# Banded attention with three buffers for P, turned one step later, its scaling shared by VectorE and ScalarE

## The diff under test

A third buffer for P is added. An item is turned in step s+3 in place of s+2, up to step 60; step 61 turns two items, and from there on the order is that of before. With it the products with the values, and the copies of their output, come one step later, but for the last ones. The exponential of item n waits for the turn of item n-3. P of odd items is scaled by ScalarE, that of even ones still by VectorE. Beside this, three of four semaphore increments in `lo` are dropped.

```diff
@@ layer
-        sb("before_keys", [P, 432], ctx=A2k)
+        es.append(sb("es2", [P, 296], ctx=A2k))
+        sb("before_keys", [P, 136], ctx=A2k)
...
@@ lo
-                nc.gpsimd.tensor_tensor(wl[U.slot][:, q], raw[U.slot][:, q], wh[U.slot][:, q].bitcast(F32),
-                                        ALU.subtract).then_inc(w_lo if x == 3 else w_part, 1)
+                last = nc.gpsimd.tensor_tensor(wl[U.slot][:, q], raw[U.slot][:, q], wh[U.slot][:, q].bitcast(F32),
+                                               ALU.subtract)
+            last.then_inc(w_lo, 1)
...
@@ swa_exp_act, swa_scale_dve, swa_turn_pe
-            if n >= 2:
-                act.wait_ge(tp_full, SWA_RB + n - 1)
-            nc.scalar.activation(es[h][:, 0:b], u[h][:, 0:b], ACT.Exp, bias=mx[:, m:m + 1], scale=-1.0,
+            if n >= 3:
+                act.wait_ge(tp_full, SWA_RB + n - 2)
+            nc.scalar.activation(es[n % 3][:, 0:b], u[h][:, 0:b], ACT.Exp, bias=mx[:, m:m + 1], scale=-1.0,
...
-            ps = es[n % 2][:, 0:swa_width(n % 16 // 2)]
+            ps = es[n % 3][:, 0:swa_width(n % 16 // 2)]
             v.wait_ge(sum_inv, ITEMS + n + 1)
-            nc.vector.tensor_scalar(ps, ps, rinv[:, n % 4:n % 4 + 1], None, ALU.mult).then_inc(p_scaled, 1)
+            nc.vector.tensor_scalar(ps, ps, rinv[:, n % 4:n % 4 + 1], None, ALU.mult).then_inc(s_scaled[0], 1)
+
+        def swa_scale_act(act, n):
+
+            ps = es[n % 3][:, 0:swa_width(n % 16 // 2)]
+            act.wait_ge(sum_inv, ITEMS + n + 1)
+            nc.scalar.activation(ps, ps, ACT.Copy, scale=rinv[:, n % 4:n % 4 + 1]).then_inc(s_scaled[1], 1)
...
-            pe.wait_ge(p_scaled, ITEMS + n + 1)
-            round_fill(pe, Round(SWA_RB + n), [es[n % 2][:, c:c + P] for c in swa_slices(n % 16 // 2)])
+            pe.wait_ge(s_scaled[n % 2], n // 2 + 1)
+            round_fill(pe, Round(SWA_RB + n), [es[n % 3][:, c:c + P] for c in swa_slices(n % 16 // 2)])
...
+        def swa_turns_at(s):
+
+            if s == STEPS - 6:
+                return s - 3, s - 2
+            return range(max(s - 3, 0), s - 2) if s < STEPS - 6 else range(s - 2, min(s - 1, ITEMS))
...
@@ swa_outs_at
-            return ((s - 8) // 4 * 2 + s % 4,) if 8 <= s < STEPS - 3 and s % 4 < 2 else ()
+            return ((s - 9) // 4 * 2 + s % 4 - 1,) if 9 <= s < STEPS - 3 and s % 4 in (1, 2) else ()
...
@@ swa_pe
-                if 0 <= s - 2 < ITEMS:
-                    swa_turn_pe(pe, s - 2)
+                for n in swa_turns_at(s):
+                    swa_turn_pe(pe, n)
                 if s < ITEMS:
                     swa_scores_pe(pe, s)
-                if s >= 7 and s % 4 == 3:
-                    swa_values_pe(pe, (s - 7) // 2)
-                    swa_values_pe(pe, (s - 7) // 2 + 1)
+                if s >= 8 and s % 4 == 0 and s < STEPS - 3:
+                    swa_values_pe(pe, (s - 8) // 2)
+                    swa_values_pe(pe, (s - 8) // 2 + 1)
+                if s == STEPS - 4:
+                    swa_values_pe(pe, GROUPS - 4)
+                    swa_values_pe(pe, GROUPS - 3)
...
@@ swa_act
-                if 0 <= s - 2 < ITEMS:
-                    swa_turned_act(act, s - 2)
+                if 0 <= s - 1 < ITEMS and s % 2 == 0:
+                    swa_scale_act(act, s - 1)
+                for n in swa_turns_at(s):
+                    swa_turned_act(act, n)
...
@@ swa_dve
                     inv_dve(v, ITEMS + s - 1)
-                    swa_scale_dve(v, s - 1)
+                    if s % 2:
+                        swa_scale_dve(v, s - 1)
...
-                if 0 <= s - 2 < ITEMS:
-                    swa_turned_dve(v, s - 2)
+                for n in swa_turns_at(s):
+                    swa_turned_dve(v, n)
```

More of the change, by code:

```diff
@@ L404, in layer @@
         raw_full = [sem(f"raw_full{s}") for s in range(2)]
-        w_hi, w_lo, w_part, w_half = sem("w_hi"), sem("w_lo"), sem("w_part"), sem("w_half")
+        w_hi, w_lo, w_half = sem("w_hi"), sem("w_lo"), sem("w_half")
+        s_scaled = [sem(f"s_scaled{h}") for h in range(2)]
         gemm_done = sem("gemm_done")
@@ L427, in layer @@
         sink_set = sem("sink_set")
-        sig_done, sig_out = sem("sig_done"), sem("sig_out")
+        sig_out = sem("sig_out")
         rope_sh, rope_mv, rope_a, rope_b = sem("rope_sh"), sem("rope_mv"), sem("rope_a"), sem("rope_b")
```

## The program it belongs to

```python
def sink_softmax(s, sinks_gr):
    sk = sinks_gr.astype(jnp.float32)[:, :, None]
    m = jnp.maximum(jnp.max(s, axis=-1, keepdims=True), sk)
    e = jnp.exp(s - m)
    return e / (jnp.sum(e, axis=-1, keepdims=True) + jnp.exp(sk - m))

def swa_band(q, k, v, k_meta, v_meta, sinks):
    ...
    s_meta = jnp.einsum('bcqgrd,bmgd->bcqgrm', qc, k_meta).astype(jnp.float32) * scale
    s_band = jnp.einsum('bcqgrd,bckgd->bcqgrk', qc, kb).astype(jnp.float32) * scale
    ...
    p = sink_softmax(jnp.concatenate([s_meta, s_band], axis=-1), sinks.reshape(G, R)).astype(v.dtype)
    o = (jnp.einsum('bcqgrm,bmgd->bcqgrd', p[..., :M], v_meta)
         + jnp.einsum('bcqgrk,bckgd->bcqgrd', p[..., M:], vb))
```

## The kernel as it stood

| | before |
|---|---|
| median of 3 executions | 1669.53 us (1668.62 to 1670.07) |
| profiled execution, own time | 1671.1 us |
| its span in the profile | 1669.3 us |
| TensorE matmuls busy | 1645.3 us, 99% |
| VectorE busy | 1082.8 us, 65% |
| ScalarE busy | 775.0 us, 46% |
| GpSimd busy | 310.8 us, 19% |
| mean granted clock | 0.999 |

### Its profile

One profiled execution on the slowest core, in us unless ns is written; L12 is line 12 of the kernel. 1 busy time (PEld: TensorE's weight loads), 2 busy tenths in 40 slices (PEclk: granted clock), 3 DMA queues, 4 the chain that ended last, 5 costly groups with the idle time before them and its releaser, 6 DMA issues.

```text
span 1669.3 us, 27414 instructions
## 1 busy us (share of the span) xinstructions
PE 1645.3 (99%) x9540; PEld 1490.1 (89%) x9540; DVE 1082.8 (65%) x2322; ACT 775.0 (46%) x1630; POOL 310.8 (19%) x438
## 2 busy tenths in 40 slices
PE   8999999999999999999999999999999999999998
PEld 8999999999999988889988998888888788888886
DVE  7566666545999533464445597778887668774744
ACT  6487787865778533341234333222222334343521
POOL 1311211125332222234523130000000000000242
PEclk9999999999999999999999999999999999999999
DMA  5221212322222455564334332343443764444641
GB/s 188 77 61 50 70 47 59 88 89 57 67 69 62 162 170 168 171 203 148 132 126 125 115 108 85 129 144 130 144 144 126 240 213 116 126 150 128 190 164 76
DMA packets 164314, 205.34 MB, mean 123 GB/s; under 512 B 16152, under 2 KB 113240, under 8 KB 164208
## 3 DMA queue, kind: packets, MB, share of 16 engines
q1 hardware_dynamic: 164208, 203.97, 38.1%
HBM read 144.85 MB, written 57.28 MB: 121 GB/s over the span
## 4 chain that ended last, share of the span: by engine, by line
PE 82%; DVE 8%; issue 3%; DMA 2%; ACT 2%; POOL 2%; SPq 0%; DVEq 0%; POOLq 0%; ACTq 0%
PE gb L530 8%; PE gb L2341 5%; PE sc L3224 5%; PE gb L3224 5%; PE gb L2876 4%; PE gb L2712 4%; PE sc L2876 4%; PE tp L3224 4%; PE tp L2876 4%; PE gb L971 4%; PE gb L972 3%; PE gb L973 3%; PE tp L838 3%; PE sc L2500 3%; PE tp L2500 3%
## 5 line engine op out<-in xcount | busy, mean ns | idle before, releaser
L971 PE MATMUL gb<-Xh,wh 128*128 128x384 f32 (+1 forms) x504 | 175.9, 349 | 0.0
L501 POOL TENSOR_TENSOR wl<-raw,wh 128x256 fp32r<-128x256 f32 x168 | 125.3, 779 | 267.4 <-ACT wh L486 175.3
L972 PE MATMUL gb<-Xh,wl 128*128 128x384 f32 (+1 forms) x504 | 170.8, 339 | 0.0
L973 PE MATMUL gb<-Xl,wh 128*128 128x384 f32 (+1 forms) x504 | 170.7, 339 | 0.0
L3348 POOL TENSOR_TENSOR wl<-raw,wh 128x1024 fp32r<-128x1024 f32 x2 | 5.3, 2634 | 561.1 <-ACT wh L3339 561.1
L530 PE MATMUL gb<-Xh,wh 128*128 128x384 f32 (+1 forms) x288 | 103.9, 361 | 0.0
L530 PE MATMUL gb<-Xh,wl 128*128 128x384 f32 (+1 forms) x288 | 97.4, 338 | 0.0
L530 PE MATMUL gb<-Xl,wh 128*128 128x384 f32 (+1 forms) x288 | 97.3, 338 | 0.0
L971 PEld LDWEIGHTS gb<-Xh,wh 128*128 128x128 f32 x504 | 94.8, 188 | 0.4
L972 PEld LDWEIGHTS gb<-Xh,wl 128*128 128x128 f32 x504 | 95.0, 188 | 0.0
L973 PEld LDWEIGHTS gb<-Xl,wh 128*128 128x128 f32 x504 | 94.8, 188 | 0.0
(11 more groups left out here) (569 smaller groups left out, 4779.9 us busy)
## 6 DMA issues: line engine op xcount, KB each, us to landing
zr<-u_scr SPq DMA_DIRECT2D x91, 256.0 KB, 3.0
raw<-in_w_in SPq DMA_DIRECT2D x70, 256.0 KB, 3.3
u_scr<-ustore SPq DMA_DIRECT2D x26, 576.0 KB, 3.7
u_scr<-ustore SPq DMA_DIRECT2D x13, 768.0 KB, 3.2
sig_scr<-sig SPq DMA_DIRECT2D x16, 576.0 KB, 3.1
raw<-in_w_up SPq DMA_DIRECT2D x36, 256.0 KB, 4.4
kc<-in_cache_fox_k SPq DMA_DIRECT2D x8, 1024.0 KB, 5.7
vc<-in_cache_fox_v SPq DMA_DIRECT2D x8, 1024.0 KB, 7.8
```

The lines of the kernel that those rows point to most:

```text
L501: nc.gpsimd.tensor_tensor(wl[U.slot][:, q], raw[U.slot][:, q], wh[U.slot][:, q].bitcast(F32), ALU.subtract).then_inc(w_lo if x == 3 else w ...
L971: nc.tensor.matmul(bank[:, 0:x1 - x0], wh[U.slot][:, ws], Xh3[:, k, x0:x1], start=(k == 0), stop=False)
L972: nc.tensor.matmul(bank[:, 0:x1 - x0], wl[U.slot][:, ws], Xh3[:, k, x0:x1], start=False, stop=False)
L973: last = nc.tensor.matmul(bank[:, 0:x1 - x0], wh[U.slot][:, ws], Xl3[:, k, x0:x1], start=False, stop=(k == KT - 1))
```

## A guess before measuring

TensorE was taken to set the time, not quite full (matmuls busy 153.40 of 157.00 us). 1669.53 us, less 8.5 us of waits for P, plus 2.0 us of stalls, gave 1663.0 us, between 1659.5 and 1668.0 us.

## Timing with the edit

Change in run time: +0.13%.

| | before | changed |
|---|---|---|
| median | 1669.43 us (1668.05 to 1670.76, 20 runs) | 1671.23 us (1670.62 to 1673.97, 20 runs) |
| profiled execution, own time | 1671.1 us | 1671.11 us |
| VectorE busy | 1082.8 us | 1068.6 us |
| ScalarE busy | 775.0 us | 785.3 us |

The ratio is 1.0013, with a 95% interval of 1.0007 to 1.0019: a small loss. The two profiled spans are equal (1669.3 us), since the profiled execution of before was a long one, 1.7 us over its median. It also lost time where the change does nothing: between 1200 and 1300 us its matmuls are busy 98.81 us, and 100.00 us in the changed kernel. So the stage of the banded attention is compared by itself. From the weight load of the first scores to that of the last product with the values it took 162.76 us before (401.64 to 564.40) and 165.12 us after (401.78 to 566.90).

The account below looks back on a forecast made before the run.

Parts of the forecast that it names:

- Removing TensorE's wait for P: TensorE's weight loads at the turn: their 5.6 and 2.9 us behind VectorE's scaling, 8.5 us in all, should nearly vanish.
- The load of ScalarE: 32 of 64 scalings at about 0.54 us add 17 us to ScalarE's 121.30 us: 138 of 157 us.
- so I leave 2 us of stalls in even steps: ScalarE's scaling waits for VectorE's inverse ahead of the copy of turned P and next exponential: 2 us added.
- The other side: Strongest opposing case: 6.4 us lost over 32 even steps plus 4 us of waits kept, 1671.4 us; no own chance.
- this very ring: Round from exponential to inverse, ScalarE's scaling, copy and next exponential outgrows TensorE's step, losing about 0.2 us per even step.
- 4 us of waits kept at the turn: Part of the opposing 1671.4 us: some of TensorE's waits for P stay, 4 us.
- within 0.2%: Whole kernel's time changes by no more than 0.2% either way; chance 0.18, against 0.74 faster and 0.08 slower.

## Looking back

### Why the prediction was wrong

**The main cause.** The scaling that ScalarE took over stands ahead of its copy of the turned P, and waits there for VectorE's inverse; VectorE then waits for that copy (20.1 us in 36 waits, 2.3 us before), and TensorE for VectorE. The number that shows it: with the same scaling moved behind the exponential, and nothing else changed, the kernel took 1664.98 us in place of 1671.23 us (ratios of 0.9968 and 1.0013 to the kernel before), and VectorE's wait for the copy fell to 8.1 us.

**Removing TensorE's wait for P: right at its place, wrong in the sum.** The prediction took 8.5 us of waits ahead of the turn as gone. They fell to 1.1 us there. But TensorE's weight loads (PEld) waited 5.5 us ahead of the products with the values and 1.8 us ahead of scores, so the total stayed at 8.4 us. A turn one step later frees TensorE only from the last link to VectorE; where the others do not run faster, it arrives early at the next link, the output sum of the step before last. In the kernel before, the turn waited for a scaling that VectorE does one step behind this sum, in its own order, so the sum was always done. The waits also moved to a dearer place. Before, a turn of three transposes behind a wait took 0.28 us from its first weight load to that of the scores, and 0.39 us without one, so that a wait there gave 0.11 us back. A wait ahead of the values gave nearly nothing back. The 8.5 us were also counted in full: with no wait of TensorE left at all (P of odd items left unscaled) the stage was 6.5 us shorter than before.

**The load of ScalarE: right in kind, and beside the point.** The prediction added 17 us to ScalarE's 121 us and found 138 of 157 us, less than VectorE had. Measured were 130.47 us, with VectorE down from 142.14 to 126.16 us, over the same 157 us. Neither was full; a busy share says nothing of two engines that wait in turn.

**The step that failed: "so I leave 2 us of stalls in even steps".** The prediction saw that the scaling waits for the inverse and stands ahead of the copy and the next exponential, and then put 2 us on it, without working it out from rows. With the odd items left unscaled the kernel took 1662.84 us, so the scaling in that place cost 8.4 us: its place 6.2 us, its work 2.1 us. (These are differences between medians of two chips, 0.7 us apart in the kernel before; in the stage the place is 7.4 us and the work 1.5 us.) The size could have been estimated. Inverse 0.14 us, scaling 0.54, copy 0.47, VectorE's low parts 0.28 and 0.42 and the output sum 0.41 us come to 2.26 us of one round (2.19 us from 506.93 us of the trace, since records overlap a little), against a step of 2.3 us on TensorE (156.23 us in 67 steps, with no wait). The masked extreme costs nothing in such a step, as it falls into VectorE's wait, but nothing is to spare for what comes behind the output sum: with the rotary work and the copy of queries in that step the next inverse began 3.18 us after the one at 506.93. The odd step ahead of it was no shorter relief: with VectorE's own scaling, the split of the queries (0.42 us) and another output sum it took 2.98 us from inverse to inverse.

**The other side, named in the prediction, is what happened.** It was told as this very ring growing beyond TensorE's step, with 1671.4 us; 1671.23 us was measured. That the number met is partly luck: its sum stands on 1661.0 us without any wait, where 1662.84 us was measured with the odd items unscaled, and on 4 us of waits kept at the turn, where 1.1 us was left. The measured ratio, 0.13% slower, falls to the outcome "within 0.2%", which had a chance of 0.18.

**The two parts of the change do not add up.** With the third buffer and the later turn, and VectorE scaling all items, the kernel took 1668.69 us, with the scaling on ScalarE alone 1670.69 us (1670.10 us before on that chip): the sum would be about 1669.3 us there, and the whole change came out 2.2 us above the kernel before in ratio. VectorE's round was nearly as long with two and with three buffers for the first two thirds of the items: the inverse of the 43rd item starts at 509.65 us in the kernel before, at 510.00 us with the scaling alone and at 510.11 us in the changed kernel. Then they part: that of the 64th starts at 556.87, 557.61 and 559.20 us. In the whole stage the changed kernel is 1.94 us longer than the one with the scaling alone (165.12 against 163.18 us), though its weight loads wait less (8.4 against 9.2 us). The dearer place of the waits makes up most of it, by an estimate from the traces. With the scaling alone all 20 waits stand ahead of a turn and give 0.11 us each back, which leaves 7.0 us; in the changed kernel only 3 do, and its waits ahead of the values delay TensorE by 0.5 us more than is listed (over its fifteen places the first weight load of the values stands 6.2 us further behind the scores than without a wait, and 0.2 us come back behind it), which makes 8.6 us. That is 1.6 of the 1.94 us; it was not tested by itself. The dropped semaphore increments on GpSimd were not tried alone. The same code runs on GpSimd in the 400 us ahead of the stage, whose first scores start at 401.64 us before and at 401.78 us after, so nothing of them is seen there.

### What to carry to other kernels

When work moves from a full engine to one with room, look first at where it lands in that engine's order. In this kernel an instruction that waited for another engine stood ahead of one whose data was ready and for which that engine waited, and this place cost more than the work. An added buffer gave slack only with the late work also placed late: the buffer with its later turn alone gave 0.1% (its interval touches no change), the late place with two buffers lost 0.6%, and both together gave 0.3%. A wait that is taken away from the consumer can move to its next link, as here from the turn to the values, when the producers' round gets no shorter, so sum up that round, instruction by instruction, against the consumer's step before counting the wait as won.

### What the runs showed of the hardware

A wait of TensorE ahead of transposes of 32-bit data costs less than it lasts. From the first weight load of a turn to that of the scores behind it, in the kernel before:

```profile
507.50 0.31 PEld L838 LDWEIGHTS tp<-ident,es 128*128 128x128 f32 x3 [0.52 <-DVE es L1722]
507.78 0.19 PEld L1678 LDWEIGHTS sc<-kk,qs 128*128 128x128 f32 x1
```

and in the changed kernel, without a wait:

```profile
505.70 0.42 PEld L841 LDWEIGHTS tp<-ident,es 128*128 128x128 f32 x3
506.09 0.19 PEld L1681 LDWEIGHTS sc<-kk,qs 128*128 128x128 f32 x1
```

The three transposes take 0.28 us after the wait and 0.39 us without one. So 0.11 us of the 0.52 us is given back, and for waits ahead of a turn the sum is more than their removal brings: with the 17 waits of the kernel before gone (third buffer, odd items left unscaled, so half of the scalings gone too) the stage was 6.5 us shorter, and 8.5 us less 17 x 0.11 us is 6.6 us. It does not hold ahead of the products with the values. There the wait listed as 0.95 us set the weight load of 509.23 us 1.14 us behind the last one of the scores, where it is 0.14 us in the kernel before (507.89 to 508.03 us), and only 0.02 us came back behind it.
